# A reworked end of the conformer branch: head means between the last taps, a mean taken in parts, an affine step on ScalarE

### Which function is being tuned?

```python
def conformer_branch(a, g, z, conv_w, conv_b, ln_w, ln_b):
    u = a * jax.nn.sigmoid(g)
    u = causal_depthwise_conv(u, conv_w, conv_b)      # 31 taps, 512 channels
    u = jax.nn.silu(layernorm(u, ln_w, ln_b))         # over the 512 channels
    return u * jax.nn.silu(z)

# in diff_attention_branch
q = apply_rope(rmsnorm(q.reshape(b, S, H, 2, D), q_norm_w), cos, sin)
k = apply_rope(rmsnorm(k.reshape(b, S, H, 2, D), k_norm_w), cos, sin)
```

### What does the change do?

- **Front of the stretch.** The first quarter of unit a1 is put ahead of the last SSD output on PE; between that output and the mean square of the SSD branch stands a quarter of a1 instead of a half.
- **First head.** PE takes the sum of q's channels between the two halves of k0, in bank 5, and that of k's between the halves of cz0, in bank 6. On DVE the two scalings stand after taps 8 and 13 of the last channel block, the unit vectors and cosines after tap 19, and the ropes behind the last tap. On ACT the roots come ahead of the evacuation of cz0, the swaps ahead of that of cz1.
- **Mean over the channels.** PE adds the first three blocks after cz2 and the fourth between the halves of cz3; each waits only for its own block's last tap.
- **Halves.** Subtraction, division and the two last steps work on two halves of the four blocks; the squares use two buffers in turn.
- **Affine step and gate.** The affine step is done by ACT, one instruction for each block, in front of the tanh of its half. The gate of z comes ahead of the conformer's root on DVE, and its tanh ahead of that root on ACT.
- **Values.** The turned values of the first head lie in bank 6, and the first scores no longer wait for their copy.

```diff
@@ tensor_engine, end of ssd, and conformer
         unit(g0, 3, 4)
+        unit(("a", l, 1), 0, 4)
         output(3, 1)
 
     def conformer(l):
         q = m.cfm
-        unit(("a", l, 1), 0, 2)
+        unit(("a", l, 1), 1, 4)
         t.wait_ge(*dve.at("ysum", l, 3, 1))
         mean_square("ssd", l)
...
         unit(("q", l, 0))
-        unit(("k", l, 0))
+        unit(("k", l, 0), 0, 2)
         mean_of_head(l, 0, 0)
-        unit(("cz", l, 0))
+        unit(("k", l, 0), 1, 2)
+        unit(("cz", l, 0), 0, 2)
+        mean_of_head(l, 0, 1)
+        unit(("cz", l, 0), 1, 2)
         unit(("cz", l, 1))
-        mean_of_head(l, 0, 1)
-        t.wait_ge(*dve.at("uc", l, NT - 1))
+        unit(("cz", l, 2))
         for c in range(NT):
+            if c == NT - 1:
+                unit(("cz", l, 3), 0, 2)
+            t.wait_ge(*dve.at("uc", l, c))
             mm = t.matmul(bank[2][:, :], m.ones, q.uc[:, c, :], start=(c == 0), stop=(c == NT - 1))
         mm.then_inc(*pe.inc("mu", l))
-        unit(("cz", l, 2))
-        unit(("cz", l, 3))
+        unit(("cz", l, 3), 1, 2)
...
-    def own_bank(h):
-        return bank[2] if h else bank[5]
+    def own_bank(h, n=1):
+        return bank[2] if h else bank[5 + n]
...
             t.wait_ge(*dve.at("qk", l, h, 1))
-            if n == 0:
-                t.wait_ge(*act.at("vtok", l, 0))
@@ scalar_engine, conformer
+        roots(l, 0)
         evac(("cz", l, 0), q.zt[:, 0, :])
+        swap(l, 0, 0)
+        swap(l, 0, 1)
         evac(("cz", l, 1), q.zt[:, 1, :])
+        evac(("cz", l, 2), q.zt[:, 2, :])
...
+        a.activation(flat(q.th4[:, :, :]), flat(q.zt[:, :, :]), ACT.Tanh, scale=0.5).then_inc(*act.inc("zth", l))
         a.wait_ge(*dve.at("ms", "cfm", l))
         a.wait_ge(*act.now())
         a.activation(q.rs[:, :], q.tmp[:, :], ACT.Abs_reciprocal_sqrt).then_inc(*act.inc("rs", "cfm", l))
...
-        a.wait_ge(*dve.at("gz", l))
         evac(("v", l, 0), m.raw[2])
-        a.wait_ge(*dve.at("affine", l))
-        a.wait_ge(*act.now())
-        a.activation(flat(q.th4[:, :, :]), flat(q.uc[:, :, :]), ACT.Tanh, scale=0.5).then_inc(*act.inc("uth", l))
+        for p in range(2):
+            a.wait_ge(*dve.at("divided", l, p))
+            for c in (2 * p, 2 * p + 1):
+                a.wait_ge(*act.now())
+                a.activation(q.uc[:, c, :], q.uc[:, c, :], ACT.Identity, scale=par1(m, "ln_w", c),
+                             bias=par1(m, "ln_b", c)).then_inc(*act.inc("affine", l, c))
+            a.wait_ge(*act.now())
+            a.activation(flat(q.th4[:, 2 * p:2 * p + 2, :]), flat(q.uc[:, 2 * p:2 * p + 2, :]), ACT.Tanh,
+                         scale=0.5).then_inc(*act.inc("uth", l, p))
@@ vector_engine, conformer, inside the loop over the taps
             for k in range(1, CFM_K):
+                if c == NT - 1 and k == 9:
+                    mean_of_head(l, 0, 0)
+                elif c == NT - 1 and k == 14:
+                    mean_of_head(l, 0, 1)
+                elif c == NT - 1 and k == 20:
+                    unit_of_head(l, 0, 0)
+                    unit_of_head(l, 0, 1)
+                    cosines(l, 0, 0)
+                    cosines(l, 0, 1)
```

More of the change, by code:

```diff
@@ L598, in conformer @@
         values_in(l, 0)
-    def own_bank(h):
-        return bank[2] if h else bank[5]
+    def own_bank(h, n=1):
+        return bank[2] if h else bank[5 + n]
     def mean_of_head(l, h, n):
         q = m.att
-        if n:
+        if n and h:
             t.wait_ge(*dve.at("ms", "qk", l, h, 0))
@@ L1219, in conformer @@
         a.activation(q.mu[:, :], bank[2][:, :], ACT.Copy, scale=1.0 / 512).then_inc(*act.inc("mu", l))
-        roots(l, 0)
-        evac(("cz", l, 2), q.zt[:, 2, :])
+        sq = (q.th, q.tmp)
         for c in range(NT):
-            a.wait_ge(*(dve.at("var", l, c - 1) if c else dve.at("centred", l)))
+            a.wait_ge(*dve.at("centred", l, c // 2))
+            if c >= 2:
+                a.wait_ge(*dve.at("var", l, c - 2))
             a.wait_ge(*act.now())
-            a.activation(q.th[:, :], q.uc[:, c, :], ACT.Square).then_inc(*act.inc("csq", l, c))
-            if c == 0:
-                swap(l, 0, 0)
-                swap(l, 0, 1)
+            a.activation(sq[c % 2][:, :], q.uc[:, c, :], ACT.Square).then_inc(*act.inc("csq", l, c))
         evac(("cz", l, 3), q.zt[:, 3, :])
+        a.wait_ge(*act.now())
+        a.activation(flat(q.th4[:, :, :]), flat(q.zt[:, :, :]), ACT.Tanh, scale=0.5).then_inc(*act.inc("zth", l))
         a.wait_ge(*dve.at("ms", "cfm", l))
@@ L1271, in values_in @@
             a.wait_ge(*act.now())
-            a.activation(q.vtok[:, :, :], chunks(bank[2 if h else 5][:, :]), ACT.Copy).then_inc(*act.inc("vtok", l, h))
+            a.activation(q.vtok[:, :, :], chunks(bank[2 if h else 6][:, :]), ACT.Copy).then_inc(*act.inc("vtok", l, h))
         def gate(h):
@@ L2044, in conformer @@
                     *dve.inc("uc", l, c))
-        mean_of_head(l, 0, 0)
-        mean_of_head(l, 0, 1)
+        zero_sumsq()
+        rope(l, 0, 0)
+        rope(l, 0, 1)
         v.wait_ge(*act.at("mu", l))
-        v.wait_ge(*dve.now())
-        v.tensor_tensor(q.uc[:, :, :], q.uc[:, :, :], q.mu[:, :].unsqueeze(1).to_broadcast([P, NT, T]),
-                        ALU.subtract).then_inc(*dve.inc("centred", l))
-        zero_sumsq()
-        unit_of_head(l, 0, 0)
-        unit_of_head(l, 0, 1)
-        cosines(l, 0, 0)
-        cosines(l, 0, 1)
+        for p in range(2):
+            half = q.uc[:, 2 * p:2 * p + 2, :]
+            v.wait_ge(*dve.now())
+            v.tensor_tensor(half, half, q.mu[:, :].unsqueeze(1).to_broadcast([P, 2, T]), ALU.subtract).then_inc(
+                *dve.inc("centred", l, p))
+        sq = (q.th, q.tmp)
         for c in range(NT):
             v.wait_ge(*act.at("csq", l, c))
-            v.wait_ge(*dve.now())
-            add_square(q.th[:, :], "var", l, c)
-        rope(l, 0, 0)
-        rope(l, 0, 1)
-        v.wait_ge(*pe.at("ms", "cfm", l))
-        rstd_sum(q.tmp[:, :], bank[2][:, :], 1.0 / 512, "cfm", l)
-        rstd(q.rs[:, :], q.tmp[:, :], "cfm", l)
-        v.wait_ge(*dve.now())
-        v.tensor_tensor(q.uc[:, :, :], q.uc[:, :, :], q.rs[:, :].unsqueeze(1).to_broadcast([P, NT, T]),
-                        ALU.mult).then_inc(*dve.inc())
-        v.wait_ge(*dve.now())
-        for c in range(NT):
-            v.wait_ge(*dve.now())
-            v.tensor_scalar(q.uc[:, c, :], q.uc[:, c, :], par1(m, "ln_w", c), par1(m, "ln_b", c), ALU.mult,
-                            ALU.add).then_inc(*dve.inc("affine", l))
+            add_square(sq[c % 2][:, :], "var", l, c)
         v.wait_ge(*act.at("zth", l))
@@ L2076, in conformer @@
                                ALU.mult).then_inc(*dve.inc("gz", l))
-        v.wait_ge(*act.at("uth", l))
-        v.wait_ge(*dve.now())
-        v.scalar_tensor_tensor(flat(q.uc[:, :, :]), flat(q.th4[:, :, :]), 1.0, flat(q.uc[:, :, :]), ALU.add,
-                               ALU.mult).then_inc(*dve.inc())
-        v.wait_ge(*dve.now())
-        v.scalar_tensor_tensor(flat(m.y[:, 8:8 + NT, :]), flat(q.uc[:, :, :]), 0.25, flat(q.zt[:, :, :]), ALU.mult,
-                               ALU.mult).then_inc(*dve.inc("cfm", l))
+        v.wait_ge(*pe.at("ms", "cfm", l))
+        rstd_sum(q.tmp[:, :], bank[2][:, :], 1.0 / 512, "cfm", l)
+        rstd(q.rs[:, :], q.tmp[:, :], "cfm", l)
+        for p in range(2):
+            half = q.uc[:, 2 * p:2 * p + 2, :]
+            v.wait_ge(*dve.now())
+            v.tensor_tensor(half, half, q.rs[:, :].unsqueeze(1).to_broadcast([P, 2, T]), ALU.mult).then_inc(
+                *dve.inc("divided", l, p))
+        for p in range(2):
+            u, th, z, y = (flat(x[:, 2 * p + at:2 * p + at + 2, :]) for x, at in ((q.uc, 0), (q.th4, 0), (q.zt, 0), (m.y, 8)))
+            v.wait_ge(*act.at("uth", l, p))
+            v.wait_ge(*dve.now())
+            v.scalar_tensor_tensor(u, th, 1.0, u, ALU.add, ALU.mult).then_inc(*dve.inc())
+            v.wait_ge(*dve.now())
+            v.scalar_tensor_tensor(y, u, 0.25, z, ALU.mult, ALU.mult).then_inc(*dve.inc("cfm", l))
     def mean_of_head(l, h, n):
         v.wait_ge(*pe.at("blk", l, h, n))
-        rstd_sum(m.att.uq[n][:, :], bank[2 if h else 5][:, :], 1.0, "qk", l, h, n)
+        rstd_sum(m.att.uq[n][:, :], bank[2 if h else 5 + n][:, :], 1.0, "qk", l, h, n)
     def unit_of_head(l, h, n):
```

5 lines of the change are left out of this document (2 added, 3 removed).

### Where does the old version spend its time?

The page is one execution under the profiler, slowest core; times in us unless marked ns, Lnnn a source line. Parts: engine busy times, 40 slices in busy tenths (PEclk is TensorE's granted clock), DMA queues, the critical chain, the costliest instruction groups (busy, mean ns, idle before and its releaser), DMA issues.

```text
span 3233.4 us, 39573 instructions
## 1 busy us (share of the span) xinstructions
PE 3041.8 (94%) x15184; PEld 2376.0 (73%) x15184; DVE 1767.9 (55%) x2401; ACT 996.2 (31%) x1710; POOL 1953.6 (60%) x1860
## 2 busy tenths in 40 slices
PE   8999999989999989999899999999899999799997
PEld 5787777668778877677787677776677777588686
DVE  6754877751284559676317533334677788600512
ACT  5334213330124331233103232223444444411422
POOL 5566666547676656655567655556466667376363
PEclk9999999999999999999999999999899999999998
DMA  5233222233223322222432222222122221232122
GB/s 201 92 103 106 79 85 85 79 109 130 91 105 107 109 74 103 72 80 80 148 126 93 80 81 69 81 81 70 53 79 72 73 79 66 80 136 101 56 94 89
DMA packets 60876, 298.67 MB, mean 92 GB/s; under 512 B 6512, under 2 KB 7408, under 8 KB 31248
## 3 DMA queue, kind: packets, MB, share of 16 engines
q1 hardware_dynamic: 38496, 251.67, 22.4%
q10 hardware_dynamic: 22192, 44.48, 4.1%
HBM read 274.04 MB, written 16.84 MB: 90 GB/s over the span
## 4 chain that ended last, share of the span: by engine, by line
PE 65%; DVE 24%; ACT 6%; issue 2%; POOL 1%; ACTq 1%; DMA 0%; DVEq 0%; SPq 0%; POOLq 0%
PE bank L420 55%; DVE bank L2043 6%; DVE h_lo L1782 1%; DVE rec_ex L2379 1%; PE bank L748 1%; DVE norm_y L1821 1%; PE bank L765 1%; PE bank L757 1%; DVE rec_cum L2351 1%; DVE newton L1761 1%; DVE rec_lk L2392 1%; DVE rec_lq L2390 1%; PE bank L635 1%; POOL w_lo L2545 1%; DVE newton L1759 1%
## 5 line engine op out<-in xcount | busy, mean ns | idle before, releaser
L420 PE MATMUL bank<-h_hi,w_lo 128*128 128x512 f32 x3712 | 1512.7, 408 | 60.8 <-POOL w_lo L2545 20.6
L420 PE MATMUL bank<-h_hi,w_hi 128*128 128x512 f32 x3712 | 1464.4, 395 | 0.0
L420 PE MATMUL bank<-h_lo,w_hi 128*128 128x512 f32 x3712 | 1463.2, 394 | 0.0
L2543 POOL TENSOR_SCALAR w_hi<-w_raw 128x512 fp32r<-128x512 f32 x928 | 687.7, 741 | 1164.7 <-PE bank L420 1114.5
L2545 POOL TENSOR_TENSOR w_lo<-w_raw,w_hi 128x512 fp32r<-128x512 f32 x928 | 1288.5, 1388 | 77.4
L420 PEld LDWEIGHTS bank<-h_hi,w_lo 128*128 128x128 f32 x3712 | 707.3, 191 | 279.0 <-issue 48.2
L420 PEld LDWEIGHTS bank<-h_hi,w_hi 128*128 128x128 f32 x3712 | 707.0, 190 | 153.8
L420 PEld LDWEIGHTS bank<-h_lo,w_hi 128*128 128x128 f32 x3712 | 708.9, 191 | 147.4 <-issue 9.1
L1005 ACT ACTIVATE raw<-bank 128x512 f32<-128x512 f32 x148 | 88.5, 598 | 423.4 <-PE bank L420 366.7
L2043 DVE SCALAR_TENSOR_TENSOR bank<-cfm_up,par,bank 128x512 f32<-128x512 f32 x232 | 175.4, 756 | 8.3
L1768 DVE TENSOR_TENSOR sumsq<-sumsq,bank 128x512 f32<-128x512 f32 x80 | 55.0, 687 | 184.4 <-ACT bank L1681 150.1
(11 more groups left out here) (360 smaller groups left out, 2762.8 us busy)
## 6 DMA issues: line engine op xcount, KB each, us to landing
w_raw<-in_wall SPq DMA_DIRECT2D x230, 1024.0 KB, 4.9
x_scratch<-xT ACTq DMA_DIRECT2D x12, 1024.0 KB, 5.1
xT<-x_scratch ACTq DMA_DIRECT2D x12, 1024.0 KB, 7.1
ssd_abc<-acs_scratch ACTq DMA_DIRECT2D x16, 512.0 KB, 3.7
first_xin<-in_x SPq DMA_DIRECT2D x4, 1024.0 KB, 11.7
out<-last_z SPq DMA_DIRECT2D x4, 1024.0 KB, 4.2
w_raw<-in_wall SPq DMA_DIRECT2D x8, 256.0 KB, 10.9
att_tq<-att_uq ACTq DMA_DIRECT2D x32, 64.0 KB
```

Of the source, the lines that this page charges most:

```text
L420: mm = t.matmul(bank[BANK[u]][:, :], w[:, CS16[k]], h[:, k, :], start=(k == 0 and w is m.w_lo[b]), stop=(k == KT - 1 and w is m.w_hi[b] an ...
L2543: g.tensor_scalar(m.w_hi[b][:, part], m.w_raw[b][:, part], 1.0, 1.0, ALU.mult, ALU.mult).then_inc(*s.hi.inc(u, n))
```

### What were the times without the change?

| | us |
|---|---|
| median of three runs (3229.74, 3229.80, 3233.24) | 3229.8 |
| the profiled execution | 3234.71 |
| its span, first to last instruction | 3233.4 |
| PE busy in it | 3041.8 (94%) |
| DVE busy | 1767.9 (55%) |
| ACT busy | 996.2 (31%) |
| POOL busy | 1953.6 (60%) |
| mean granted clock of TensorE | 0.976 of full speed |

### What was expected?

The prediction took PE's standing still or running slowly, and DVE's releases, to bound the kernel. Gains of 5.8 + 22.1 + 1.4 = 29.3 us from the 3229.8 us median gave 3200.5 us, range 3194 to 3210.

### Faster or slower?

Change in run time: -0.85%.

The changed kernel took 3204.18 us (median of four runs, 3200.55 to 3205.37) beside 3229.77 us (four runs, 3227.4 to 3233.24) for the kernel before: a ratio of 0.9915, 95% interval 0.9902 to 0.9927. By the medians that is 25.6 us less, by the interval 23.6 to 31.7; 29.3 was forecast. Against the forecast time of 3200.5 the median is 3.7 us high, inside the range. The profiled executions lie 29.84 us apart (3234.71 and 3204.87, spans 3233.4 and 3203.6).

The account below looks back on a forecast made before the run.

Parts of the forecast that it names:

- Front: Last SSD output to the SSD branch's mean square (t0): t0 comes 1.8 and 4.0 us earlier, together 5.8.
- bounds 4.5 (the lower clock stays) and 6.8 (it goes): Front's gain: 4.5 us if PE still falls to the lower clock, 6.8 if the shorter wait keeps full clock.
- Middle: From t0 to the first scores: PE's waits go, leaving 157.5 us at full clock; gain 10.4 and 11.7, together 22.1.
- The cover for the taps: At the channel mean: DVE ends its taps 119.2 to 121.9 us after t0, PE arrives at 124.9; 3 to 5.7 left.
- Rival B: Ten head steps each held for a long POOL step, 1.39 us; PE stands 8.2 us per layer; 3217 us, chance 0.07.
- the cover of the conformer's end: Before the scores: conformer's last DVE step ends about 4 us ahead of the first scores.
- the longer chain that the prediction weighed: Affine to tanh: with a table switch of about 2.66 us, chain 1.4 us longer, cover 2.4 instead of 4, sum unchanged.
- The wait for the copy: At the first scores: the 3.4 us wait for copied values goes once the scores no longer wait for the copy.
- Behind: First scores to first turn: gain 1.3 and 0.1 us, with a new wait of about 1.5 us for DVE's weights.
- Rival A: Short waits that stay each drop PE's clock; front gives 4.5, later drops cost 1 to 2 us; 3206, chance 0.14.
- C: Conformer's end is late through contention on DVE's halves; the second scores wait; 3205.5 us, chance 0.08.
- D: ACT's in-order evacuations behind the swaps hold banks for cz2 and cz3; 3240.5 us at 20 us a layer, chance 0.03.

Follow-up runs that it names:

- front_only: The kernel before plus only a quarter of unit a1 ahead of the last SSD output; ratio 0.9985 to the kernel before.
- no_front: The changed kernel with the first half of a1 behind the last SSD output again; ratio 0.9926 to the kernel before.
- affine_on_dve: The changed kernel with the affine step back on VectorE, the halves kept; ratio 0.9924 to the kernel before.
- value_bank_only: The kernel before with copied values in a second bank and no wait for the copy at the first scores; ratio 0.9988 to the kernel before.
- copy_wait_back: The changed kernel with the first scores waiting for the value copy again, the copy in its own bank; ratio 0.9914 to the kernel before.
- after_again: The changed kernel measured once more with no edit; ratio 0.9905 to the kernel before.
- mean_early: The changed kernel with the mean over channels ahead of cz2 again and in one go; ratio 1.0001 to the kernel before.
- more_front: The changed kernel with two more eighths of unit a1 moved into the waits at the front; ratio 0.9912 to the kernel before.
- head_behind_taps: The changed kernel with VectorE's steps of the first head behind all taps; ratio 0.9953 to the kernel before.

### Why the prediction held, step by step

*Front, 5.8 forecast, 5.63 measured* (1.70 and 3.93). The step is shown by front_only and no_front. Of the bounds 4.5 (the lower clock stays) and 6.8 (it goes) neither came. The 1.28 us wait left the clock at 1.00, so the condition of the 6.8 was met, but what should follow from it was not: VectorE's last sum ended 6.93 and 6.92 us after the output began, against 6.91 and 6.89 before. In layer 1 the output's matmuls gave way to a1 0.6 us sooner (after 2.53 us, against 3.13), and one of VectorE's steps took that back: the product with the gate (L2010, at 1166.00) lasted 1.53 us, against 0.80 (L2000), because it met more of a running POOL split; both ended some 0.55 us behind the end of that split, as the head steps below did.

*Middle, 22.1 forecast, 22.2 measured* (10.50 and 11.73), and the length of 157.5 us was met at 157.39 and 157.40. The single figure for the work of the ten passes, 4.0 us, is layer 0's; clock times length gives 4.5 in layer 1 (7.33 x 0.62). The costs taken off, 1.5 and 2.8, held even so. The cover for the taps was read rightly. VectorE's and ScalarE's rows of the changed kernel:

```profile
438.54 0.69 DVE L1769 TENSOR_TENSOR newton<-att_tq 128x512 f32<-128x512 f32 x1
...
448.78 0.98 DVE L2115 TENSOR_TENSOR att_rk<-att_uk,con 128x512 f32<-128x512 f32 x1
...
457.72 0.75 DVE L2062 SCALAR_TENSOR_TENSOR cfm_uc<-cfm_up,par,bank 128x512 f32<-128x512 f32 x1
```

```profile
449.63 0.60 ACT L1008 ACTIVATE cfm_zt<-bank 128x512 f32<-128x512 f32 x1 [14.58 <-DVE att_rq L2115]
```

The head steps began 102.0 us after t0 (forecast 102.9), ended their ten in 11.2 us (7.65 to 10.4 forecast), the taps ended at 121.9 (119.2 to 121.9), PE came at 125.1 (124.9). So the stretched case was the true one and 3 us were left. cz1 was out at 113.7 (112 to 115.5). The releaser named for that evacuation is the head step that writes `att_rq`, but that was through 0.9 us earlier (447.16 + 1.59). The evacuation began 0.1 us behind the second swap's four issues (447.08, 2.44 long): the swap held it, as forecast.

The ten head steps grew by 3.6 us beside POOL, and unevenly: seven took 0.69 to 0.98 us, three 1.59 to 1.66. VectorE's row of one of them, and POOL's row beside it:

```profile
444.37 1.66 DVE L1773 SCALAR_TENSOR_TENSOR att_tk<-newton,att_tk 128x512 f32<-128x512 f32 x1
```

```profile
443.88 1.60 POOL L2557 TENSOR_TENSOR w_lo<-w_raw,w_hi 128x512 fp32r<-128x512 f32 x1
```

Each step that grew began while one of POOL's splits (its steps that write `w_hi` and `w_lo`) ran, and ended 0.53 to 0.55 us behind that split's end (here 446.03 against 445.48). The Trainium skill, "SBUF — State Buffer", Who interferes with whom, says that a VectorE instruction with two SBUF inputs contends with a GpSimd instruction that reads SBUF, over a port pair that is an exclusive lock. The trace agrees. Rival B had this mechanism, but not its price: a step paid for what was left of the split that it met, 3.6 us for all ten, and not 1.39 us each.

*What was wrong in the middle: the cover of the conformer's end.* That end was forecast 4 us ahead of the scores; it came 0.23 us ahead in layer 0 (491.50 + 2.20 against 493.93) and 0.36 in layer 1. VectorE's and ScalarE's rows of that chain:

```profile
472.95 2.71 DVE L2079 SCALAR_TENSOR_TENSOR cfm_zt<-cfm_th,cfm_zt 128x2048 f32<-128x2048 f32 x1 [3.14 <-ACT cfm_th L1236]
...
486.04 1.65 DVE L2093 SCALAR_TENSOR_TENSOR cfm_uc<-cfm_th,cfm_uc 128x1024 f32<-128x1024 f32 x1 [1.88 <-ACT cfm_th L1248]
487.71 2.21 DVE L2095 SCALAR_TENSOR_TENSOR xT<-cfm_uc,cfm_zt 128x1024 f32<-128x1024 f32 x1
490.02 1.45 DVE L2093 SCALAR_TENSOR_TENSOR cfm_uc<-cfm_th,cfm_uc 128x1024 f32<-128x1024 f32 x1
491.50 2.20 DVE L2095 SCALAR_TENSOR_TENSOR xT<-cfm_uc,cfm_zt 128x1024 f32<-128x1024 f32 x1
```

```profile
481.96 1.67 ACT L1245 ACTIVATE cfm_uc<-cfm_uc,par 128x512 f32<-128x512 f32 x2 [1.38 <-DVE cfm_uc L2087]
...
487.80 1.06 ACT L1248 ACTIVATE cfm_th<-cfm_uc 128x1024 f32<-128x1024 f32 x1
```

Three things were missed. The gate of z, which the prediction called a mere reordering, stands ahead of the root and waits 3.14 us for ScalarE; the root's first step comes only when it is through, so the affine waits 1.38 us for the division. The last two halves were priced at 2.8 us for the half behind the last tanh, but the first half was still running then: from that tanh's end (488.86) it took 4.84. And the steps of 1024 columns took 1.45 to 2.21 us where half of a whole step is 1.29; each began during one of POOL's splits. The sum did not change, since 0.2 us is enough; affine_on_dve shows what an end 2.3 us later costs. The table load ahead of the first tanh took 1.28 us (at 483.64) and the tanh began at 484.94, so the longer chain that the prediction weighed did not come.

*The wait for the copy.* The prediction read the row as a wait of its own that goes when the dependence goes. value_bank_only and copy_wait_back show that it stood for the conformer's end. The sum was right because that end moved too, 167.1 us after t0 before and 157.2 after; the prediction had reckoned with it as a cover, not as what PE waited for. About 7.0 us of this is the mean square of the conformer, which came 143.9 us after t0 before and 136.9 now; 2.9 is the shorter end. PE's rows of that mean square, before and in the changed kernel:

```profile
481.81 1.02 PE L453 MATMUL bank<-sumsq,con 128*128 128x512 f32 x2
```

```profile
473.43 1.02 PE L453 MATMUL bank<-sumsq,con 128*128 128x512 f32 x2
```

*Behind, 1.4 forecast, 2.9 measured.* The turn waits for VectorE's first weights, as said, but 0.5 and 0.4 us, not 1.5: the weights were ready 5.67 us after the scores (498.20 + 1.40 - 493.93), not 6.28. The step that failed is the carrying over of a chain whose steps vary: one of them took 0.17 us here (L2140) and 0.77 in the trace of before (L2128). VectorE's rows, of the changed kernel and of that step before:

```profile
495.45 0.17 DVE L2140 TENSOR_SCALAR att_sm<-att_sm 128x2 f32<-128x2 f32 x1
...
498.20 1.40 DVE L2149 SCALAR_TENSOR_TENSOR att_sc<-att_sc,att_sm,att_sc 128x128 f32<-128x128 f32 x1
```

```profile
507.30 0.77 DVE L2128 TENSOR_SCALAR att_sm<-att_sm 128x2 f32<-128x2 f32 x1
```

*The rest, 0 forecast, 1.0 us lost* between the two traces; after_again shows that this moves by over 3 us for one program. The sum's closeness (29.3 against 29.8 between the profiled executions, 25.6 between the medians) is therefore partly luck; the terms to the first turn were 1.5 us too small. Rival A did not come in the changed stretch, B's wait did not come but was 3 us away (mean_early and more_front show it), C missed by 0.2 us, D is what head_behind_taps shows.

### What carries over to other kernels?

A wait's releaser may itself be waiting: follow it to the engine that is last, and ask what that engine's end will be after the change, before the wait is booked as a gain. A change that prepares work earlier pays only if work that needs none of it is moved into the gap; here the same edits gave 0 or 0.9% by where one and a half units stood. When one wait is covered, list the distance of every other hand-over in the stretch (here 3 us at the taps, 0.2 at the conformer's end), and suspect the smallest first. It need not be the next bound: when two eighths of a1 were moved, the taps bound first, because VectorE's steps came later too.
